# PSUM banks chosen oldest first, and the first block's norm products moved from VectorE to GpSimd

### What does this kernel compute?

```python
for i in range(DEPTH):                       # DEPTH = 4, D_MODEL = 1024
    h = rms_norm(x, norm_g[i]) * (1.0 + sc) + sh
    o = conv_mixer(h, ...) if i % 2 == 0 else retention_mixer(h, ...)
    x = x + gt * o
y = rms_norm(x, final_norm_g)

def rms_norm(x, g):
    return x * lax.rsqrt(mean(x * x) + EPS) * g
def conv_mixer(h, ...):
    a, b, g = split(h @ w_in, 3)             # 3 x 2048 channels
    u = depthwise_conv(a * sigmoid(b), 31) + dw_b
    return (silu(layer_norm(u)) * silu(g)) @ w_out
def retention_mixer(h, ...):                 # 4 heads, forward and backward scan
    q, k, v, g = split(h @ w_in)
    return (head_norm(scan(q, k, v)) * silu(g)) @ w_out
```

### What was edited?

Banks are no longer taken in turn: `take_of` takes the bank of the ring that was put longest ago, whatever ring put it there, and the first modulation groups use the ring TAIL in place of the banks 0 to 4. For the layers 1 to 3, GpSimd computes the products of the first block, x times the inverse root only; ScalarE applies the scale together with the shift. VectorE's tail keeps the two other blocks at the steps where they were. GpSimd issues the first loads and the two memsets of the next layer ahead of these products, and what followed them behind.

```diff
@@ -71,20 +71,17 @@
         self.rewind()
 
     def rewind(self):
-        self.turn = {}
+        self.puts = 0
+        self.age = {}
         self.holder = {}
 
-    def take(self, key, lo, n):
-        i = self.turn.get((lo, n), 0)
-        self.turn[(lo, n)] = (i + 1) % n
-        return self.put(key, lo + i)
-
     def take_of(self, key, ring):
-        i = self.turn.get(ring, 0)
-        self.turn[ring] = (i + 1) % len(ring)
-        return self.put(key, ring[i])
+
+        return self.put(key, min(ring, key=lambda b: (self.age.get(b, 0), b)))
 
     def put(self, key, bank):
+        self.puts += 1
+        self.age[bank] = self.puts
         before = self.holder.get(bank)
         self.holder[bank] = key
         self.where[key] = bank
@@ -346,6 +343,10 @@
                   *x_in, *ada0_in, *wa_in, *wb_in, *ada_in, *ext_in, *st_out[0], *st_out[1], *y_out]
         banks = Banks()
 
+        def scaled(l, bi):
+
+            return pool_done if 0 < l < NL and bi == 0 else dve_done
+
         def ada_slot(l, ot):
             return ot % 4
 
@@ -385,18 +386,15 @@
             q = Stream(e)
             todo = []
 
-            def claim(key, lo=0, n=5, at=None, ring=None):
-                if ring is not None:
-                    bank, before = banks.take_of(key, ring)
-                else:
-                    bank, before = banks.put(key, at) if at is not None else banks.take(key, lo, n)
+            def claim(key, at=None, ring=None):
+                bank, before = banks.take_of(key, ring) if at is None else banks.put(key, at)
                 for c in (act_done, dve_done):
                     if ("free", before) in c.table:
                         q.wait_ge(c, ("free", before))
                 return ps[bank]
 
             def mod_group(l, ot):
-                pm = claim(("mod", l, ot), ring=ALL if l == 2 and ot < 16 else CONV if l or ot >= 16 else None)
+                pm = claim(("mod", l, ot), ring=ALL if l == 2 and ot < 16 else CONV if l or ot >= 16 else TAIL)
                 if (l, ot // 16) == (0, 0):
                     q.wait_ge(ada0_in[ot % 8 // 2], "w")
                     w = ADA0[:, ot].rearrange("p (k m) -> p k m", k=8)
@@ -682,21 +680,23 @@
                 q.wait_ge(pool_done, "ones")
                 rs = rsb(l, bi)
                 if bi > 0 and l > 0:
-                    q.wait_ge(dve_done, ("xn", l, bi - 1, 7))
+                    q.wait_ge(scaled(l, bi - 1), ("xn", l, bi - 1, 7))
                 e.activation(out=rs, in_=ps[PSTATS[bi]][:, :n], func=AF.Ln, bias=EPSC[:], scale=1.0).then_inc(*act_done.mark(("free", ("ms", l, bi))))
                 q.wait_ge(act_done, ("free", ("ms", l, bi)))
                 e.activation(out=rs, in_=rs, func=AF.Exp, scale=-0.5).then_inc(*act_done.mark(("rs", l, bi)))
 
             def rms_ht(l, kt, bi):
                 t0, n = BLKS[bi]
-                q.wait_ge(dve_done, ("xn", l, bi, kt))
+                q.wait_ge(scaled(l, bi), ("xn", l, bi, kt))
+                if l > 0:
+                    q.wait_ge(dve_done, ("gm", l))
                 sh = MODS[l][:, kt, cond_of(bi):cond_of(bi) + 1]
                 if l % 2 == 0:
                     to, of = HT[:, kt, t0:t0 + n], TF[kt % 4][:, :n]
                 else:
                     to = chunks_of(HT[:, kt, t0:t0 + n].rearrange("p (t i) -> p t i", i=128))
                     of = TF[kt % 4][:, :n].rearrange("p (f t m) -> p f t m", t=n // 128, m=32)
-                e.activation(out=to, in_=of, func=AF.Identity, bias=sh, scale=1.0).then_inc(*act_done.mark(("ht", l, bi, kt)))
+                e.activation(out=to, in_=of, func=AF.Identity, bias=sh, scale=GMS[l][:, kt, 0:1] if scaled(l, bi) is pool_done else 1.0).then_inc(*act_done.mark(("ht", l, bi, kt)))
 
             def rms_block(l, bi):
                 for kt in range(8):
@@ -1057,7 +1057,7 @@
             def tail(l, add):
                 for i, (ft, bi) in enumerate(STEPS):
                     add(ft, bi)
-                    if i >= 12:
+                    if i >= (20 if l + 1 < NL else 12):
                         rms_scale(l + 1, *STEPS[i - 12])
                 for kt, bi in STEPS[12:]:
                     rms_scale(l + 1, kt, bi)
@@ -1285,6 +1285,20 @@
                 for _ in range(min(k, len(todo))):
                     mod_load(*todo.pop(0))
 
+            def first_block(l):
+
+                n = BLKS[0][1]
+                for kt in range(8):
+                    q.wait_ge(act_done, ("rs", l, 0))
+                    q.wait_ge(dve_done, x_done(l - 1, kt, 0))
+                    if l % 2 == 1:
+                        q.wait_ge(act_done, ("yb", l - 1, 15, 2))
+                    else:
+                        q.wait_ge(act_done, ("sgo", l - 1, H - 1, 9))
+                    if kt >= 4:
+                        q.wait_ge(act_done, ("ht", l, 0, kt - 4))
+                    e.tensor_tensor(out=TF[kt % 4][:, :n], in0=XT[:, kt, 0:n], in1=rsb(l, 0), op=ALU.mult).then_inc(*pool_done.mark(("xn", l, 0, kt)))
+
             def conv_wab(l, j, ct):
                 if l == 0 and ct in (4, 5):
                     q.wait_ge(pe_done, ("b", l, ct - 4, 2))
@@ -1299,7 +1313,7 @@
                 q.wait_ge(pe_done, ("g", l, ct - 4, 2) if ct >= 4 else ("b", l, 14 + ct // 2, 2))
                 e.dma_start(out=gate_weights(ct).rearrange("p k m -> p (k m)"), in_=cwin_d[j, ct, :, 2048:3072], max_dma_last_dim=4096).then_inc(*wg_in[ct % 4].mark(("g", l, ct)))
 
-            def conv_layer(l, j):
+            def conv_first(l, j):
                 conv_wab(l, j, 0)
                 conv_wab(l, j, 1)
                 if l == 0:
@@ -1311,7 +1325,11 @@
                     q.wait_ge(pe_done, ("mod", l, 15))
                 e.memset(WB[0][:, 0:2880], 0.0)
                 e.memset(WB[1][:, 0:2880], 0.0).then_inc(*pool_done.mark(("up0", l)))
-                if l > 0:
+
+            def conv_layer(l, j):
+                if l == 0:
+                    conv_first(l, j)
+                else:
                     mod_drain(4)
                     conv_wab(l, j, 2)
                     conv_wab(l, j, 3)
@@ -1329,6 +1347,8 @@
                     conv_wg(l, j, ct)
                     if ct % 2 == 1:
                         conv_wo(l, j, ct // 2)
+                ret_first(l + 1, j)
+                first_block(l + 1)
 
             def conv_wo(l, j, ft):
                 q.wait_ge(pe_done, ("y", l, 15, 3))
@@ -1362,10 +1382,12 @@
                 w = rwout_d[j, h].rearrange("p (c n) -> p c n", c=4)
                 e.dma_start(out=WO[c % 2], in_=w[:, :, c * 256:(c + 1) * 256]).then_inc(*wo_in[c % 2].mark((l, h, c)))
 
-            def ret_layer(l, j):
+            def ret_first(l, j):
                 ret_qk(l, j, 0)
                 ret_vg(l, j, 0, 0)
                 ret_vg(l, j, 0, 1)
+
+            def ret_layer(l, j):
                 for h in range(H):
                     if h + 1 < H:
                         ret_qk(l, j, h + 1)
@@ -1385,6 +1407,9 @@
                 q.wait_ge(dve_done, ("qs", l, 3, 2))
                 e.dma_start(out=WO3.rearrange("p c n -> p (c n)"), in_=rwout_d[j, 3], max_dma_last_dim=4096).then_inc(*wo3_in.mark(l))
                 mod_drain(6)
+                if l + 1 < NL:
+                    conv_first(l + 1, j + 1)
+                    first_block(l + 1)
 
             e.memset(ONESD[:], 1.0 / D)
             e.memset(EPSC[:], EPS)
...
```

More of the change, by code:

```diff
@@ L1462, in sync_program @@
                 for kt in range(8):
-                    q.wait_ge(dve_done, ("xn", NL, bi, kt))
+                    q.wait_ge(scaled(NL, bi), ("xn", NL, bi, kt))
                     e.dma_start(out=yT_v[:, kt, t0:t0 + n], in_=TF[kt % 4][:, :n]).then_inc(*y_out[kt % 4].mark((bi, kt)))
```

### What does the profiler show before the change?

How to read it: one execution, slowest core, us unless ns; L and a number is a source line. 1 busy time by engine, 2 the same in 40 slices (tenths; PEclk the granted TensorE clock), 3 DMA queues, 4 the chain that set the end, 5 groups by cost and what they waited for, 6 DMA issues and landing times.

```text
span 1756.3 us, 29335 instructions; the slowest of 8 cores (1744.8 to 1756.3 us)
## 1 busy us (share of the span) xinstructions
PE 1598.7 (91%) x9496; PEld 851.6 (48%) x9496; DVE 1024.7 (58%) x1878; ACT 838.5 (48%) x1601; POOL 169.4 (10%) x285
## 2 busy tenths in 40 slices
PE   1799998998999999998978999999899999999885
PEld 0356665443544455444435666544355454444442
DVE  1456454793446566664866454559535566656576
ACT  1622223674446644456472222267634754464744
POOL 3001111110000000001301111011000000010000
PEclk9999999998999999999999999999999999999998
DMA  9567674556035451636814677547601626164133
GB/s 207 105 115 138 122 146 86 85 90 120 1 49 169 84 153 31 148 79 140 167 22 87 121 145 122 112 86 115 120 1 18 179 54 154 55 144 108 73 85 120
DMA packets 134596, 182.45 MB, mean 104 GB/s; under 512 B 16048, under 2 KB 63152, under 8 KB 133936
## 3 DMA queue, kind: packets, MB, share of 16 engines
q0 software_dynamic: 58656, 92.29, 34.1%
q1 hardware_dynamic: 75792, 88.28, 15.7%
HBM read 203.32 MB, written 47.19 MB: 143 GB/s over the span
## 4 chain that ended last, share of the span: by engine, by line
PE 70%; DVE 9%; DMA 7%; issue 5%; ACT 4%; SPq 4%; POOL 0%; DVEq 0%; ACTq 0%; POOLq 0%
PE ps L435 14%; PE ps L524 11%; PE ps L503 8%; PE ps L446 6%; PE ps L515 6%; PE ps L600 5%; DMA ADA<-rwout 3%; PE ps L575 3%; DVE TF L1104 3%; SPq L1434 2%; DMA XT<-xT 2%; DVE AR L1050 2%; PE ps L436 2%; PE ps L601 2%; PE ps L525 2%
## 5 line engine op out<-in xcount | busy, mean ns | idle before, releaser
L524 PE MATMUL ps<-WB,HT 128*128 128x512 bf16 x1120 | 272.5, 384 | 9.0 <-ACT AR L890 3.5
L435 PE MATMUL ps<-HT,WA 128*128 128x512 bf16 (+1 forms) x1260 | 262.3, 351 | 11.5 <-ACT HT L699 6.5
L1055 DVE SCALAR_TENSOR_TENSOR XT<-ps,MOD,XT 128x512 f32<-128x512 f32 (+1 forms) x240 | 151.3, 657 | 129.4 <-PE ps L505 79.5
L435 PEld LDWEIGHTS ps<-HT,WA 128*128 128x128 bf16 x1260 | 122.8, 99 | 120.8 <-issue 21.9
L524 PEld LDWEIGHTS ps<-WB,HT 128*128 128x128 bf16 x1120 | 109.3, 99 | 144.1 <-issue 20.0
L1010 DVE TENSOR_TENSOR WB<-ps,FST 128x512 bf16<-128x512 f32 (+1 forms) x96 | 57.6, 602 | 193.3 <-ACT FST L715 193.3
L446 PE MATMUL ps<-AR 128*128 128x320 bf16 x1024 | 163.5, 304 | 6.3 <-DMA AR<-WB 6.3
L996 DVE TENSOR_TENSOR AR<-ID,ARF 128x1152 bf16<-128x1152 bf16 x128 | 164.8, 1352 | 2.1 <-PE ps L448 0.5
L715 ACT ACTIVATE FST<-ps 128x512 f32<-128x512 f32 (+1 forms) x96 | 50.3, 525 | 225.4 <-PE ps L436 220.0
L503 PE MATMUL ps<-AR 128*128 128x512 bf16 (+1 forms) x720 | 140.9, 349 | 17.2 <-DVE AR L1050 9.2
L491 PE MATMUL ps<-HT,WA 128*128 128x512 bf16 (+1 forms) x672 | 136.3, 343 | 3.2 <-ACT TB L784 2.1
(11 more groups left out here) (194 smaller groups left out, 2627.9 us busy)
## 6 DMA issues: line engine op xcount, KB each, us to landing
st<-FST SPq DMA_DIRECT2D x160, 256.0 KB, 2.5
WA<-cwin POOLq DMA_DIRECT2D x92, 256.0 KB, 5.3
WB<-rwvg POOLq DMA_DIRECT2D x16, 1024.0 KB, 11.8
AR<-WB SPq DMA_DIRECT2D x256, 45.0 KB, 4.3
ADA<-adaw POOLq DMA_DIRECT2D x32, 256.0 KB, 5.5
FST<-adaw POOLq DMA_DIRECT2D x32, 256.0 KB, 5.8
AR<-cwout POOLq DMA_DIRECT2D x16, 512.0 KB, 6.5
WA<-rwqk POOLq DMA_DIRECT2D x32, 256.0 KB, 6.2
```

The costliest lines, as they stand in the source:

```text
L435: e.matmul(pa[:, :n], lhsT=w[:, kt, :], rhs=HT[:, kt, t0:t0 + n], start=(kt == 0), stop=False)
L524: e.matmul(pv[:], lhsT=HT[:, kt, t * 128:(t + 1) * 128], rhs=wv[:, kt, :], start=(kt == 0), stop=False)
L1055: e.scalar_tensor_tensor(out=XT[:, ft, t0:t0 + n], in0=pbank(key)[:, :n], scalar=MODS[l][:, 16 + ft, cond_of(bi):cond_of(bi) + 1], in1=XT[ ...
```

### What were the times without the change?

| what | value |
|---|---|
| time, median of 3 runs (lowest to highest) | 1764.35 us (1760.16 to 1766.06) |
| the profiled execution: its time, and the span of its slowest core | 1757.86 us, 1756.3 us |
| spans of the eight cores | 1744.8 to 1756.3 us |
| busy share: TensorE, VectorE, ScalarE, GpSimd | 91%, 58%, 48%, 10% |
| TensorE's idle time before a sum of squares, released by ScalarE | 58.0 us, 30 times |
| TensorE's idle time before an output matmul of a conv layer, released by VectorE by the profile | 9.2 us and 8.1 us, once each |
| TensorE's idle time before an output matmul of a retention layer, released by ScalarE | 4.5 us, once |

### What happened to the run time?

Faster: a run takes 0.56% less time than it did.

The changed kernel takes 1752.24 us (median of 20 executions, lowest 1747.10), the kernel before 1762.98 us in the same comparison. The ratio is 0.9944 with a 95% interval of 0.9927 to 0.9961, which is 6.9 to 12.9 us of 1762.98, 9.9 us at its middle; the two medians differ by 10.7 us. The profiled execution of after took 1758.38 us, 6 us over its own median, and that of before 1757.86 us. So the two pages look alike (spans 1756.8 and 1756.3 us), and the reading goes by stages, on core 6 of both, where lines are shown.

The account below looks back on a forecast made before the run. The prediction took TensorE, busy 91% of the span, as the bound, with time to come only from its waits. Its terms, 4.7 + 3 + 5 + 0.5 - 1, made about 12 us, giving 1752 us, range 1743 to 1760.

Parts of the forecast that it names:

- The three waits go: At the tail starts of layers 0, 2 and 3, the change removes TensorE's waits of 9.15, 8.08 and 4.49 us.
- Not all comes back: Layer 0's first sum of squares needs ScalarE's first square, done at about 413.4 us; TensorE would wait from near 409.
- Layer 0: 4.7 us forecast: Gain at layer 0's tail start, 3.7 to 5.8 us, entered in the sum as 4.7.
- layer 2: about 3: Gain at layer 2's tail start, by the same reading as layer 0, about 3 us.
- layer 3: 5: Gain at layer 3's tail start, where the tail waits 4.49 us for the transposes' eviction, about 5 us.
- Layer 1's "under 1": Gain in layer 1, under 1 us, entered in the sum as 0.5.
- the low clock as a possibility: After TensorE's new wait in layer 0's tail, perhaps the lower clock; 15 matmuls took 5.37 us after the old wait.
- GpSimd brings nothing and costs about 1 us: GpSimd takes eight operations from VectorE per tail; in layer 1's tail this buys nothing, with 1 us allowed for slower products.
- Conv tails were paced by TensorE: Conv tails are paced by TensorE and gain nothing from moving products to GpSimd.
- The forecast way to slower: GpSimd's products need 3 us each, stalling ScalarE's squares in all three tails: 1771 us; chance of slower 0.03.

### Why was the prediction right, and where it was off?

The main cause of the measured gain of 9.9 us (ratio 0.9944) is the choice of a PSUM bank at the start of three tails, the 24 steps of output matmuls, additions and sums of squares that end each layer. Banks had been taken in turn from rings (sets of banks that overlap), with one turn for each ring, so that at a change of ring the turn could stand at a bank taken just before. By the order of the claims the tails of layers 0 and 3 began in the bank taken last, that of layer 2 in the last but one. TensorE then waited 9.15, 4.49 and 8.08 us for ScalarE to read what it had just written, while the oldest bank stood free. With the kernel before altered at the tails' starts alone, the conv tails went from 86.0 and 85.0 us to 81.9 and 82.4 us, and layer 3 from 420.9 to 415.4 us, as with oldest first everywhere (82.2, 82.4, 415.4).

**The three waits go.** Forecast, and right: 9.15 and 8.08 us became 0.91 each, 4.49 us was gone. It had been read from two things. The wait ended right after a silu, though the profile named VectorE as the releaser; and the order of the claims puts layer 0's first tail tile in the last gate's bank. When the bank alone was changed, the wait went, which settles it against the named releaser. That layer 2 repeats this holds with one difference: its tile took the bank of the last gate but one. In the kernel before TensorE starts behind that gate's silu, and the last silu comes later (core 6):

```profile
1247.16 0.36 ACT L784 ACTIVATE TB<-ps 128x256 bf16<-128x256 f32 x1
...
1248.35 0.36 ACT L784 ACTIVATE TB<-ps 128x256 bf16<-128x256 f32 x1
```

So its wait was the shorter one, 8.08 us that end at 1247.87.

**Not all comes back.** Forecast: the first sum of squares must wait for ScalarE's first square, TensorE would stand idle at about 409 us, perhaps with a lower clock behind it. Right: it waited 4.33 us from 410.2 us, the next tile took 5.98 us in place of 3.40 at a granted clock of 0.55, and of 21.7 us of waits 11.1 us were saved in the stages. That it was the preparation of the next retention layer's decays, about 9 us of ScalarE with VectorE beside it, is shown: with it moved behind the eighth step of the changed kernel's tails, these fell from 82.1 and 82.6 to 75.7 us each; with the old banks the same move gave a ratio of 1.0007, as the bank wait ended later there. The drop of the clock agrees with what the Trainium skill, TensorE: Matmul & The Clock Gate, Part 1, states, that the clock depends on how busy TensorE has lately been: by the trace it stood idle for 4.33 us just before.

**The terms.** Layer 0: 4.7 us forecast, 3.9 measured; layer 2: about 3, measured 2.4; layer 3: 5, measured 4.8. Layer 1's "under 1", counted as 0.5, was not there in the end: its tail had a bank wait of 2.41 us, which also went, and its first sum of squares came 0.3 us earlier on core 6; but from that sum to layer 2 it took 30.9 us before and 31.5 us with oldest first alone. The mis-sized terms are those of layers 0 and 2: the sum counted the low clock as a possibility inside its range, 3.7 to 5.8 us for layer 0, and took the middle, and the low clock came in full. On the six cores whose TensorE records are complete, layer 0's first sum of squares came 5.75 us earlier after the last gate (24.96 to 19.21) and the step behind it took 1.95 us longer (3.67 to 5.62). In layer 2 it came 4.6 us earlier, and that step took 2.6 us longer. On core 6 the tile at the low clock held TensorE 5.8 us in the changed kernel, against 5.2 us after layer 0's old wait. The terms add up to 12.2 us, about 2 us more than the ratio's 9.9. That the predicted 1752 us fell on the measured 1752.24 us is luck: this comparison's time before was 1.4 us under the 1764.35 us that the prediction started from, and its medians lie 10.7 us apart.

**GpSimd brings nothing and costs about 1 us.** Right by layer 1's tail, which grew from 30.9 to 32.0 us with GpSimd's products and the old banks; the time, 1760.54 us against 1760.19 (ratio 1.0000, interval 0.9966 to 1.0033), can neither show nor exclude 1 us. Conv tails were paced by TensorE, and in layer 1's tail ScalarE had been busy 11.09 of 12.00 us, so the time taken from VectorE (9.68 to 3.17 us there) lay off the path. A product takes 1.26 us, more than the 1.05 us that a step of a 256-token tile took before; with GpSimd's products the sums of squares of these tiles stand 1.22 to 1.23 us apart on core 6. That the products now pace these steps fits the cost, but no run varied a product's time. The Trainium skill, GPSIMD Engine Reference, section 3.1, gives 4497 ns for GpSimd's addition of two fp32 tensors of 2048 elements; a quarter of it, an estimate of 1.12 us, lies 0.14 us under the trace. The forecast way to slower, products of 3 us, did not come.

**What stays open.** In the profile of the changed kernel layer 1 took 401.0 us from its first matmul to its tail, with 397.3 us before. The profiles of the seven kernels measured fall into two groups: the four with banks in turn, also the one with the tails' starts changed alone, have 397.1 to 398.0 us; the three with oldest first everywhere have 399.5, 401.0 and 401.5 us. Single cores lie between 392 and 402 us in the first group and 396 and 405 in the second, and each profile is one execution. As the kernel with only the tails' starts changed has the earlier tail and 397.1 us, the earlier tail is not enough to explain it. TensorE's idle time in that stretch was 21.3 to 21.8 us in the first group and 23.3 to 24.6 in the second; of it 2.8 to 3.8 and 4.5 to 5.6 us were waits for loads of output weights. Whether the other bank choices move TensorE against these loads, or the seven executions fell so by chance, the runs do not settle.

### What carries over to other kernels?

Where rings of buffers overlap, a turn kept for each ring can pick a buffer taken just before at each change of ring. Look at the first claim behind each change, and compare the end of the wait with who last read that buffer, not with the releaser that the profile names. Before counting a removed wait as gain, look for the next thing that the same engine will need: here that was 9 us of another engine's preparation, which cost nothing until the wait went, and could then be moved for a further 13 us of stages (18 us in all by the ratio of 0.9897, interval 0.9856 to 0.9938). And a rule that is needed at a few places need not be used at all of them: here the choice at the tails' starts alone gave the same three gains.

### What did the runs show of the hardware?

The clock took back part of the gain twice. In the tails of layers 0 and 2 on core 6, the tile behind TensorE's wait of 4.33 us took 5.98 and 5.97 us in place of 3.40 for 15 matmuls; in the first of the two the granted clock was 0.55, near the lower level of 1.2 GHz. With ScalarE's preparation of the decays moved behind the eighth step the wait was gone, and the tile behind the first sum of squares took 3.40 us.

In the kernel before, three instructions of VectorE of one form (16 elements, SBUF to SBUF) took 0.175, 0.176 and 2.302 us on core 6; in the kernel after the long one took 2.296 us. On all eight cores of both kernels the long one, 2.30 us, lies in layer 1 under a memset of GpSimd and ends within 0.04 us of it; this is core 6 of before:

```profile
872.34 2.50 POOL L1313 MEMSET WB<- 128x2880 bf16 x1
...
872.57 2.30 DVE L960 TENSOR_SCALAR GM<-MOD 128x16 f32<-128x16 f32 x1
```

The Trainium skill, GPSIMD Engine Reference, section 8, says that GpSimd shares its SBUF interfaces with VectorE, in contention with VectorE's instructions in a 2-port perf mode or with two SBUF inputs; that this one ends with the memset agrees, if it ran in such a mode, which the trace does not show. The additions to x of 512 tokens, with one input in PSUM, took 0.75 us beside GpSimd's products as without them.
